# Condition columns on TensorE and VectorE, the input norm folded, and the convolution taps moved from GpSimd to VectorE

**Profiler page.** The page is one execution under the profiler, slowest core; times in us unless marked ns, Lnnn a source line. Parts: engine busy times, 40 slices in busy tenths (PEclk is TensorE's granted clock), DMA queues, the critical chain, the costliest instruction groups (busy, mean ns, idle before and its releaser), DMA issues. The chain is left out here.

```text
span 2891.4 us, 32862 instructions
## 1 busy us (share of the span) xinstructions
PE 2380.4 (82%) x10244; PEld 1812.0 (63%) x10244; DVE 1661.5 (57%) x2413; ACT 1296.4 (45%) x1877; POOL 410.9 (14%) x404
## 2 busy tenths in 40 slices
PE   2978995599999999951689889999698638799996
PEld 1666574477777777741555668878486415588783
DVE  8679753488888888737346333332434954333323
ACT  2543433188888878730224254431313432444323
POOL 3442100523323233215000000000000000000000
PEclk7989996799999999975789989999898758899998
DMA  6442111489999999927110122223121001122221
GB/s 252 138 145 93 46 60 72 89 314 380 370 365 371 367 350 358 330 84 259 49 64 1 59 73 96 93 102 102 44 96 64 1 0 59 58 94 101 95 102 51
DMA packets 123538, 422.50 MB, mean 146 GB/s; under 512 B 20864, under 2 KB 20992, under 8 KB 123200
## 3 DMA queue, kind: packets, MB, share of 16 engines
q1 hardware_dynamic: 96832, 367.30, 35.9%
q0 software_dynamic: 25232, 50.66, 4.7%
q10 hardware_dynamic: 1392, 3.53, 0.3%
HBM read 419.16 MB, written 39.47 MB: 159 GB/s over the span
## 5 line engine op out<-in xcount | busy, mean ns | idle before, releaser
L276 PE MATMUL PS<-HTh,wh 128*128 128x512 f32 x1248 | 503.7, 404 | 96.4 <-DVE HTl L990 41.3
L188 DVE TENSOR_TENSOR wl<-raw,wh 128x1024 fp32r<-128x1024 f32 x239 | 304.9, 1277 | 470.7 <-ACT wh L183 466.1
L188 DVE TENSOR_TENSOR wl<-eraw,wh 128x1024 fp32r<-128x1024 f32 x384 | 459.9, 1224 | 77.4 <-ACT wh L183 76.3
L277 PE MATMUL PS<-HTl,wh 128*128 128x512 f32 x1248 | 493.6, 396 | 0.0
L278 PE MATMUL PS<-HTh,wl 128*128 128x512 f32 x1248 | 492.2, 394 | 0.0
L183 ACT ACTIVATE wh<-raw 128x1024 fp32r<-128x1024 f32 x239 | 252.7, 1059 | 493.7 <-PE PS L278 461.0
L183 ACT ACTIVATE wh<-eraw 128x1024 fp32r<-128x1024 f32 x384 | 392.3, 1053 | 107.4 <-DMA eraw<-wstream 85.1
L276 PEld LDWEIGHTS PS<-HTh,wh 128*128 128x128 f32 x1248 | 239.6, 192 | 160.4 <-issue 57.9
L277 PEld LDWEIGHTS PS<-HTl,wh 128*128 128x128 f32 x1248 | 239.2, 192 | 51.4 <-issue 2.8
L278 PEld LDWEIGHTS PS<-HTh,wl 128*128 128x128 f32 x1248 | 239.0, 191 | 51.5
L276 PE MATMUL PS<-wh,XTh 128*128 128x512 f32 x536 | 225.6, 421 | 15.0 <-DVE wl L2083 10.6
(11 more groups left out here) (377 smaller groups left out, 3797.6 us busy)
## 6 DMA issues: line engine op xcount, KB each, us to landing
eraw<-wstream SPq DMA_DIRECT2D x192, 1024.0 KB, 15.6
raw<-wstream SPq DMA_DIRECT2D x240, 512.0 KB, 3.2
ada_w<-wada SPq DMA_DIRECT2D x32, 512.0 KB, 4.4
eraw<-wexp SPq DMA_DIRECT2D x9, 1024.0 KB, 10.9
ada_wb<-wada SPq DMA_DIRECT2D x2, 2048.0 KB, 16.5
X<-xT SPq DMA_DIRECT2D x4, 512.0 KB, 7.4
ada_w<-wada SPq DMA_DIRECT2D x1, 2048.0 KB, 22.5
h2rows<-H2R ACTq DMA_DIRECT2D x1, 2048.0 KB, 6.6
```

Source lines behind the costliest of these rows:

```text
L188: nc.vector.tensor_tensor(wl[:, ci % RING, :], src, wh[:, ci % RING, :].bitcast(F32), ALU.subtract).then_inc(split_done, 1)
L276: nc.tensor.matmul(o, lh, rh, start=start, stop=False)
L277: nc.tensor.matmul(o, lh, rl, start=False, stop=False)
```

**Old kernel.**

| | before |
|---|---|
| median of 3 runs | 2882.67 us (2882.62 to 2883.87) |
| profiled execution: its own time / span | 2893.18 us / 2891.4 us |
| mean granted TensorE clock | 0.906 |
| PE / DVE / ACT / POOL busy, share of the span | 82% / 57% / 45% / 14% |

**Computes.**

```python
ada = jax.nn.silu(c) @ w_ada + b_ada                 # 1024 -> 6 x 1024
shift1, scale1, gate1, shift2, scale2, gate2 = split(ada, 6)
h = rms_norm(x, norm1_g) * (1 + scale1) + shift1
xc, bg, cg, q, k, v, qi, ki, wi = split(h @ w_in)
conv_out = bg * short_conv(cg * xc, conv_w)          # 3 taps along the tokens
# rms_norm and partial rope on q, k, ki; rope on qi
attn_out = dsa_attention(q, k, v, qi, ki, wi)        # top 128 keys by index scores
x = x + gate1 * (concatenate([conv_out, attn_out]) @ w_out)
h2 = rms_norm(x, norm2_g) * (1 + scale2) + shift2
x = x + gate2 * moe(h2, ...)
```

**Modification.** GpSimd keeps no arithmetic in the first block. Columns 0 to 7 (shift1) become 64 matmuls of a 128x128 weight tile by one column of silu(c), summed in PSUM; their chunks of `w_ada` are stored untransposed for this. Columns 8 to 39 are one VectorE operation each, 24 of them placed by `ADA_HOOK` beside the projections; columns 40 to 47 (gate2) are read after the attention and summed during the output projection. The norm becomes x times amul times 1/rms in one VectorE operation, ScalarE adds the shift and writes the high part, and VectorE writes the rest in one operation. The taps are three VectorE operations. Rope and index scores are placed one chunk later, and the order of the first transfers is new.

```diff
+            ADA_HOOK = [2, 2, 2, 3, 3, 3, 4, 4, 4, 5, 5, 6, 6, 7, 8, 9] + list(range(10, 18))
...
+                sp.dma_start(K[:, 0:CONST_EARLY], consts[:, 0:CONST_EARLY]).then_inc(sem("consts_in"), 16)
                 for g in range(4):
                     sp.dma_start(X[:, 2 * g:2 * g + 2, :], xT[:, 2 * g:2 * g + 2, :]).then_inc(x_in[g], 16)
-                a = 0
-                for t, at, n, s_, _ in ADA0:
-                    sp.dma_start(t[:, at:at + n, :], wada[a:a + n].rearrange("c p n -> p c n")).then_inc(ada_in[s_], 16)
-                    a += n
-            for c in range(RING):
-                sp.dma_start(raw[:, c, :], wstream[c]).then_inc(raw_arrived[c], 16)
+                sp.dma_start(ada_wb[:, 6:10, :], wada[8:12].rearrange("c p n -> p c n")).then_inc(scale_in, 16)
+                sp.dma_start(ada_wb[:, 0:4, :], wada[0:4].rearrange("c p n -> p c n")).then_inc(shift_in[0], 16)
+                sp.dma_start(ada_w[:], wada[12:16].rearrange("c p n -> p c n")).then_inc(ada_in[0], 16)
+                for c in range(2):
+                    sp.dma_start(raw[:, c, :], wstream[c]).then_inc(raw_arrived[c], 16)
...
+                for c in range(2, RING):
+                    sp.dma_start(raw[:, c, :], wstream[c]).then_inc(raw_arrived[c], 16)
             sp.dma_start(K[:, CONST_EARLY:CONST_N], consts[:, CONST_EARLY:CONST_N]).then_inc(sem("consts_late"), 16)
             if first:
                 for c in range(4):
-                    sp.wait_ge(ada_used, 13 + c)
+                    sp.wait_ge(ada_used, 5 + c)
                     sp.dma_start(ada_w[:, c, :], wada[16 + c]).then_inc(ada_in[c], 16)
-                for c in range(RING, RING * TURNS0):
+                for c in range(RING, 36):
                     sp.wait_ge(split_done, c + 1 - RING)
                     sp.dma_start(raw[:, c % RING, :], wstream[c]).then_inc(raw_arrived[c % RING], 16)
-                    for n in range(max(4, 2 * c - 8), min(32, 2 * c - 6)):
-                        sp.wait_ge(ada_late, n - 3)
-                        sp.dma_start(ada_w[:, n % 4, :], wada[16 + n]).then_inc(ada_in[n % 4], 16)
-            with sp.Fori(TURNS0, EXPERT0 // RING) as i:
-                for c in range(RING):
-                    sp.wait_ge(split_done, i * RING + (c + 1 - RING))
-                    sp.dma_start(raw[:, c, :], wstream[i * RING + c]).then_inc(raw_arrived[c], 16)
+                    for n in range(4, 24):
+                        if ADA_HOOK[n - 4] + 3 == c:
+                            sp.wait_ge(ada_used, 8 + n - 3)
+                            sp.dma_start(ada_w[:, n % 4, :], wada[16 + n]).then_inc(ada_in[n % 4], 16)
...
-            def ada(dve, a):
...
+            def ada(dve, w, a):
                 nc.vector.scalar_tensor_tensor(out=w, in0=w, scalar=1.0, in1=csilb[:], op0=ALU.mult, op1=ALU.mult,
                                                accum_out=adac[:, a:a + 1]).then_inc(ada_used, 1)
 
-            def ada_rest(act, n):
-                act.wait_ge(sem("ada_mult"), n + 1)
-                w = ada_w[:, n % 4, :]
-                nc.scalar.activation(w, w, ACT.Copy, accum_out=adac[:, 16 + n:17 + n]).then_inc(ada_late, 1)
+            def ada_late(dve, n):
+                dve.wait_ge(ada_in[n % 4], 16 * (n // 4 + 1 + (1, 0, 0, 0)[n % 4]))
+                ada(dve, ada_w[:, n % 4, :], 16 + n)
+            def ada_gate(dve, n):
+                if n % 4 == 0:
+                    dve.wait_ge(ada_in[n // 4], 16 * (8 if n == 0 else 7))
+                ada(dve, ada_g[:, n, :], 40 + n)
...
+                def shift(g):
+                    pe.wait_ge(shift_in[g], 16 * (g + 1))
+                    for kt in range(4 * g, 4 * g + 4):
+                        for m in range(DT):
+                            mm = nc.tensor.matmul(PS[:, 4, m:m + 1], ada_k[kt][:, m * P:(m + 1) * P], csil[:, kt:kt + 1],
+                                                  start=kt == 0 and m == 0, stop=kt == DT - 1 and m == DT - 1)
+                    return mm
                 pe.wait_ge(ones_in, 32)
                 for m in range(DT):
                     pe.wait_ge(n_sq, q0 + m + 1)
                     nc.tensor.matmul(PS[:, 7, :], const("ones"), sq[:, m % 2, :], start=m == 0,
                                      stop=m == DT - 1).then_inc(n_used, 1)
+                pe.wait_ge(sem("csil"), 1)
+                shift(0)
+                shift(1).then_inc(sem("shifts"), 1)
...
-                for c in range(AHEAD):
+                for c in range(2):
                     split_act(act, c)
-                act.wait_ge(sem("cond_a"), 1)
                 for m in range(DT):
                     act.wait_ge(n_mul, ml0 + m + 1)
                     nc.scalar.activation(Hh(m), HF[:, m, :], ACT.Identity, bias=cond[:, m:m + 1],
-                                         scale=amul[:, m:m + 1]).then_inc(n_high, 1)
-            @stage("pool")
-            def _(pool):
-                for g in range(4):
-                    pool.wait_ge(x_in[g], 16)
-                pool.wait_ge(n_inv, iv0 + 1)
-                for m in range(DT):
-                    nc.gpsimd.tensor_tensor(HF[:, m, :], Xm(m), rstd[:], ALU.mult).then_inc(n_mul, 1)
-                pool.wait_ge(sem("csil"), 1)
-                for n in range(32):
-                    pool.wait_ge(ada_in[n % 4], ADA_FIRST[n % 4] + 16 * (n // 4 + 1))
-                    w = ada_w[:, n % 4, :]
-                    nc.gpsimd.tensor_tensor(w, w, csilb[:], ALU.mult).then_inc(sem("ada_mult"), 1)
+                                         scale=1.0).then_inc(n_high, 1)
+                    if m == 0:
+                        split_act(act, 2)
 
             @stage("dve")
             def _(dve):
                 rope_angles(dve)
-                dve.wait_ge(sem("csil"), 1)
+                dve.wait_ge(sem("csil"), 2)
+                dve.wait_ge(scale_in, 16)
                 for a in range(4):
-                    ada(dve, a)
+                    ada(dve, ada_t[a], 8 + a)
                 dve.wait_ge(n_root, rt0 + 1)
-                dve.drain()
-                nc.vector.reciprocal(rstd[:], rstd[:]).then_inc(n_inv, 1)
-                for a in range(4, 16):
-                    ada(dve, a)
-                dve.wait_ge(ada_used, 16)
+                nc.vector.reciprocal(rstd[:], rstd[:])
+                dve.wait_ge(ada_in[0], 16)
+                for a in range(4, 8):
+                    ada(dve, ada_t[a], 8 + a)
+                dve.wait_ge(split_high, 2)
+                split_dve(dve, 0)
+                split_dve(dve, 1)
+                dve.wait_ge(ada_used, 8)
                 a = COL_AT["b_ada"][0]
-                nc.vector.tensor_tensor(cond[:, 0:16], adac[:, 0:16], C[:, a:a + 16], ALU.add)
+                nc.vector.tensor_tensor(cond[:, 8:16], adac[:, 8:16], C[:, a + 8:a + 16], ALU.add)
                 dve.drain()
                 g = COL_AT["norm1_g"][0]
-                nc.vector.tensor_scalar(amul[:, 0:8], cond[:, 8:16], 1.0, None, ALU.add)
-                dve.drain()
-                nc.vector.tensor_tensor(amul[:, 0:8], amul[:, 0:8], C[:, g:g + 8], ALU.mult)
-                dve.drain().then_inc(sem("cond_a"), 1)
-                split_dve(dve, 0)
+                nc.vector.scalar_tensor_tensor(out=amul[:, 0:8], in0=cond[:, 8:16], scalar=1.0, in1=C[:, g:g + 8],
+                                               op0=ALU.add, op1=ALU.mult)
+                dve.wait_ge(sem("shifts"), 1)
+                nc.vector.tensor_tensor(cond[:, 0:8], PS[:, 4, 0:8], C[:, a:a + 8], ALU.add)
+                dve.drain()
+                def scaled(m):
+                    nc.vector.scalar_tensor_tensor(out=HF[:, m, :], in0=Xm(m), scalar=amul[:, m:m + 1], in1=rstd[:],
+                                                   op0=ALU.mult, op1=ALU.mult).then_inc(n_mul, 1)
+                scaled(0)
                 for m in range(DT):
+                    if m + 1 < DT:
+                        scaled(m + 1)
                     dve.wait_ge(n_high, hg0 + m + 1)
-                    h = HF[:, m, :]
-                    nc.vector.tensor_scalar(h, h, amul[:, m:m + 1], cond[:, m:m + 1], ALU.mult, ALU.add)
-                    if m == 0:
-                        split_dve(dve, 1)
-                    dve.drain()
-                    nc.vector.tensor_tensor(Hl(m), h, Hh(m).bitcast(F32), ALU.subtract).then_inc(norm_out, 1)
+                    nc.vector.scalar_tensor_tensor(out=Hl(m), in0=HF[:, m, :], scalar=cond[:, m:m + 1],
+                                                   in1=Hh(m).bitcast(F32), op0=ALU.add, op1=ALU.subtract).then_inc(norm_out, 1)
...
-                if c == 3:
+                if c == 4:
                     rotate(pe, 0)
-                if 4 <= c <= 7:
-                    rotate(pe, c - 2)
                 if 7 <= c <= 14:
                     sums(pe, c - 1)
-                if 5 <= c <= 8:
-                    index_scores(pe, c - 5)
-                if 8 <= c <= 15:
```

(153 more changed lines are left out.)

**Predicted.** The prediction took VectorE as the limit, setting TensorE's wait at the start and fullest from 210 us. It summed 2882.7 - 19 (start) - 10 (projections) + 3 (attention) = about 2857 us, range 2843 to 2870.

**Outcome.** Slower: a run takes 1.4% more time than it did.

| | before | after |
|---|---|---|
| median | 2883.27 us (2882.62 to 2884.77, 4 runs) | 2922.11 us (2919.90 to 2924.93, 4 runs) |
| ratio of the times, 95% interval | | 1.0136 (1.0120 to 1.0152): slower by 38.8 us |
| profiled execution: its own time / span | 2893.18 us / 2891.4 us | 2923.00 us / 2921.1 us |
| mean granted TensorE clock | 0.906 | 0.901 |

The prediction was 2857 us with a range of 2843 to 2870, and faster with a chance of 0.94. The kernel became slower.

The account below looks back on a forecast made before the run.

Parts of the forecast that it names:

- 10 us gained: Projections: in VectorE's full part, some 20 us recovered from slowed operations against 10 us of added work.
- added sums against recovered operations: Projections, VectorE: column sums add 24 x 1.2 = 29 us; splits recover from 1669 to about 1220 ns, rope products 2106 to 690.
- The start, 19 us forecast: Start: first large matmul near 44.5 us instead of 63.4, since VectorE keeps eight of sixteen sums, without GpSimd's multiplies alongside.
- as forecast (36): Start: VectorE should be ready near 36 us, keeping eight of the sixteen sums.
- not at 31: Start: the weights of the last 32 shift matmuls were estimated to land at 31 us, letting those matmuls start.
- 40 to 46 us: Start: end of the last 32 shift matmuls; all 64 take about 15 us at full clock, more at half.
- Attention, 3 us charged: Attention: 3 us lost, with taps adding 8 us to VectorE, TensorE busy 30 of 30 us and gate weights read late.
- The prediction's strongest case against itself: Sums and taps (37 us) all on VectorE's full path, slowed operations had slack, only the start's 19 us return: 2901 us.
- The chance of 0.03 for slower: Whole kernel: chance given to slower by over 0.2%, beside 0.94 for faster and 0.03 for within 0.2%.

**Why the prediction was wrong.**

**The main cause.** The changed kernel lost 49.0 us in the projections, 187.8 to 236.8 us from the first large matmul to the first attention product, and it lost them to the order of the transfers on SyncE. Refills of the condition weights stood behind weight chunk c and waited for VectorE's sums of step c-3, a step that starts with the split of chunk c itself. The next chunk could therefore not be issued until this one had landed and been used. ScalarE waited 89.3 us for the stream between 60 and 300 us, where it had not waited at all. With the refills one chunk later, and nothing else altered, that wait was 6.4 us, the projections took 173.8 us and the kernel 2860.05 us in place of 2922.11. So the order cost 63.0 us in the projections, and the rest of the change gained 14.0 there. The same order put into the old kernel, with nothing else of the change, cost it 19.3 us. TensorE stood still for part of the loop, and its granted clock fell there. After, 80 to 150 us (busy us of PE, PEld, DVE, ACT, POOL, then the granted clock, the DMA share and GB/s):

```profile
80.00:100.00 20.00, 9.00 (x32) 6.70 (x31) 9.58 (x16) 5.16 (x7) 0.00 (x0) 0.68 0.43 138
100.00:150.00 50.00, 35.74 (x105) 22.43 (x104) 20.63 (x33) 11.05 (x19) 0.00 (x0) 0.72 0.32 113
```

The same with the refills one chunk later:

```profile
80.00:100.00 20.00, 19.93 (x84) 14.84 (x84) 16.34 (x24) 6.16 (x8) 0.00 (x0) 1.00 0.74 270
100.00:150.00 50.00, 49.01 (x209) 33.79 (x208) 33.86 (x57) 23.64 (x44) 0.00 (x0) 1.00 0.32 115
```

The rate of the transfers was not the limit in the loop: 138 GB/s from 80 to 100 us, where the kernel with the later refills moved 270.

**The step that failed: "10 us gained" in the projections.** The prediction weighed only work on VectorE there, added sums against recovered operations, and took it for granted that the weights would be there. The new transfer order stood in the diff, and the sum had no term for it; the term that was left out measured 63.0 us. What decided was the distance of 3 chunks between a step of sums and the place of its refills, against 4 in the old code; one had to ask of each wait in SyncE's program which chunk VectorE needs before it can end that wait.

**Within that step, the reasoning on work held.** VectorE's operations that fell on a GpSimd multiply had been slow. Rows of before, two splits and two rope products:

```profile
202.85 2.38 POOL L960 TENSOR_TENSOR ada_w<-ada_w,csilb 128x1024 f32<-128x1024 f32 x1 [4.44 <-DMA ada_w<-wada]
203.03 3.29 DVE L188 TENSOR_TENSOR wl<-raw,wh 128x1024 fp32r<-128x1024 f32 x1
205.73 2.85 POOL L960 TENSOR_TENSOR ada_w<-ada_w,csilb 128x1024 f32<-128x1024 f32 x1 [0.49 <-DMA ada_w<-wada]
...
206.91 2.22 DVE L1105 TENSOR_TENSOR Q<-Q,CS 128x512 f32<-128x512 f32 x1
...
238.06 1.23 DVE L188 TENSOR_TENSOR wl<-raw,wh 128x1024 fp32r<-128x1024 f32 x1
...
239.80 0.68 DVE L1105 TENSOR_TENSOR Q<-Q,CS 128x512 f32<-128x512 f32 x1
```

No GpSimd operation stands beside the last two. After the change a rope product on K took 680 ns (2106 and 1448 ns in the mean in two traces of before) and a split 1225 (1669). What matters is the overlap in time: in the old kernel with its refills one chunk earlier GpSimd made the same multiplies, VectorE's rope products and splits fell almost wholly between them, and they took 682 and 1225 ns. The Trainium skill, SBUF — State Buffer, section "Who interferes with whom", says that a `tensor_tensor` with both inputs in SBUF contends with GpSimd's reads; these rows agree. Once the refills stood one chunk later the projections took 173.8 us, 14.0 less than before, where 10 had been forecast. The added sums were cheap there: cutting seven eighths of them, 22.4 us of work, brought the attention forward by 5.8 us. How the 14.0 us divide between the recovered operations, the work taken off ScalarE and the later placing of rope and index scores was not tried. That this kernel's 2860.05 us lie so near the forecast of 2857 is in part luck: 4 us more than forecast in the projections stand against 7 less in the start.

**The start, 19 us forecast, 11.5 measured.** The first large matmul came at 51.8 us instead of 63.3. VectorE was ready at 35 us, as forecast (36). But the second half of the shift weights landed at 35.3 us and not at 31 (the DMA share was still 1.02 from 30 to 35 us), and its 32 matmuls took 13.8 us at a granted clock of 0.50, which is the lower of the two levels, 1.2 GHz; four matmuls of the old kernel at full clock had taken 0.95 us, so 32 would take 7.6. The forecast had put the end of these matmuls at 40 to 46 us; it came at 49.1.

**Attention, 3 us charged, 1.9 measured;** with the refills one chunk later 2.3. The gate weights, read after the attention, cost nothing that can be seen: from the last attention product to the last write of X it took 53.1 us both before and after.

**The prediction's strongest case against itself** was that the added sums and taps lie on VectorE's full path, at 2901 us. The direction came true and the mechanism did not: VectorE was emptier than before, 16.91 of 30 us busy from 210 us, where it had been 27.12. The chance of 0.03 for slower was far too small for a change that rewrote a queue with waits in it.

**What to carry to other kernels.**

A queue that carries two streams is as far ahead as its slowest wait. When transfers of one stream stand between those of another, write down for every wait in the issuing engine's program which consumer step ends it, and whether that step needs a transfer that stands behind the wait or just ahead of it; the steps in between are the real prefetch distance, whatever the ring's size. In a profile it shows as busy shares that fall on all engines at once, with the waits ending on a DMA whose own issue is late; there, read the issuing engine's timeline before weighing any work.

**What the runs showed of the hardware.**

In the changed kernel a matmul of one column with a 128x128 fp32 weight tile is two instructions, each with its weight load, and 32 such matmuls took 13.8 us at the lower clock, 0.43 us each, though the moving side is a single column. All 64 took 24.6 us in two halves. The second half kept TensorE's weight loads busy 13.73 of 15 us from 35 to 50 us, and the granted clock stayed at 0.50 all the while:

```profile
35.00:50.00 15.00, 13.81 (x64) 13.73 (x64) 0.78 (x2) 0.00 (x0) 0.00 (x0) 0.50 0.85 344
```

So this stretch, busy by the profile, did not bring the clock back. It rose behind the first large matmuls, which began at 51.83 us: they took 0.63 us each at first and 0.39 us from 56.6 us on.
